# A transformer block on eight cores: masks in fp32r, norm rows by transposes, the first two V blocks weight by weight, gate biases loaded into the gates

**Profiler page.** How to read it: one execution, slowest core, us unless ns; L and a number is a source line. 1 busy time by engine, 2 the same in 40 slices (tenths; PEclk the granted TensorE clock), 3 DMA queues, 4 the chain that set the end, 5 groups by cost and what they waited for, 6 DMA issues and landing times.

```text
span 389.7 us, 4868 instructions; the slowest of 8 cores (384.5 to 389.7 us)
## 1 busy us (share of the span) xinstructions
PE 364.1 (93%) x1742; PEld 294.0 (75%) x1742; DVE 304.3 (78%) x358; ACT 256.0 (66%) x364; POOL 60.5 (16%) x59
## 2 busy tenths in 40 slices
PE   6699999999999779999998988999989999999994
PEld 6588878888889569988776767776777888888872
DVE  3765432855685967887799989999999999889983
ACT  1686532755544886877767897585679776777771
POOL 2489200000050440000223006000021000000001
PEclk9699999999999998999999999999999999999999
DMA  7999320750351477535538999999999999999921
GB/s 231 337 332 343 122 91 0 194 185 0 108 151 66 120 263 210 200 135 170 219 122 258 284 226 303 317 317 349 342 318 312 341 338 338 324 306 349 351 100 54
DMA packets 25544, 88.91 MB, mean 228 GB/s; under 512 B 2984, under 2 KB 3240, under 8 KB 25512
## 3 DMA queue, kind: packets, MB, share of 16 engines
q1 hardware_dynamic: 23616, 84.42, 66.9%
q10 hardware_dynamic: 1904, 4.18, 4.0%
HBM read 88.06 MB, written 0.52 MB: 227 GB/s over the span
## 4 chain that ended last, share of the span: by engine, by line
PE 52%; DVE 25%; ACT 8%; issue 7%; DMA 6%; ACTq 0%; SPq 0%; DVEq 0%; POOLq 0%; POOL 0%
DVE w_lo L979 11%; PE acc L1449 7%; PE acc L1455 7%; PE acc L1452 6%; PE acc L390 5%; PE acc L391 5%; PE acc L392 5%; DMA gate_bias<-in_b_branch 4%; PE wide L1432 3%; PE wide L1431 3%; PE wide L1437 3%; DVE fk L1060 2%; PE turn_ps L1535 2%; DMA raw<-in_weights 2%; ACT fk L835 2%
## 5 line engine op out<-in xcount | busy, mean ns | idle before, releaser
L979 DVE TENSOR_TENSOR w_lo<-raw,w_hi 128x1024 fp32r<-128x1024 f32 x54 | 68.0, 1280 | 12.5 <-ACT w_hi L750 12.1
L979 DVE TENSOR_TENSOR w_lo<-raw_keys,w_hi 128x1024 fp32r<-128x1024 f32 x49 | 61.8, 1284 | 3.8 <-ACT w_hi L750 3.1
L750 ACT ACTIVATE w_hi<-raw 128x1024 fp32r<-128x1024 f32 x56 | 57.5, 1055 | 4.3 <-DMA raw<-in_weights 3.9
L750 ACT ACTIVATE w_hi<-raw_keys 128x1024 fp32r<-128x1024 f32 x50 | 51.2, 1054 | 1.0 <-PE acc L1455 1.0
L390 PE MATMUL acc<-w_hi,xg 128*128 128x512 f32 (+1 forms) x80 | 31.2, 391 | 5.6 <-DVE w_lo L979 5.6
L391 PE MATMUL acc<-w_lo,xg 128*128 128x512 f32 (+1 forms) x80 | 31.0, 387 | 0.0
L392 PE MATMUL acc<-w_hi,xg 128*128 128x512 f32 (+1 forms) x80 | 30.8, 385 | 0.0
L979 DVE TENSOR_TENSOR w_lo<-raw_heads,w_hi 128x1024 fp32r<-128x1024 f32 x24 | 28.2, 1221 | 1.3 <-ACT w_hi L750 1.1
L1449 PE MATMUL acc<-w_hi,hT_hi 128*128 128x512 f32 x88 | 28.7, 407 | 0.0
L1455 PE MATMUL acc<-w_lo,hT_hi 128*128 128x512 f32 x88 | 27.7, 396 | 0.0
L1452 PE MATMUL acc<-w_hi,hT_lo 128*128 128x512 f32 x84 | 26.5, 396 | 0.0
(11 more groups left out here) (236 smaller groups left out, 863.0 us busy)
## 6 DMA issues: line engine op xcount, KB each, us to landing
raw<-in_weights SPq DMA_DIRECT2D x56, 512.0 KB, 8.7
raw_keys<-in_weights SPq DMA_DIRECT2D x50, 512.0 KB, 18.3
raw_heads<-in_weights SPq DMA_DIRECT2D x24, 512.0 KB, 18.7
raw_tail<-in_weights SPq DMA_DIRECT2D x10, 512.0 KB, 19.0
raw<-in_x_rows SPq DMA_DIRECT2D x8, 512.0 KB, 13.0
x_in<-in_x_blocks SPq DMA_DIRECT2D x6, 512.0 KB, 12.5
gate_bias<-in_b_branch ACTq DMA_DIRECT2D x6, 256.0 KB, 8.7
x_in<-in_x_blocks SPq DMA_DIRECT2D x4, 256.0 KB, 8.7
```

The source lines that it names most:

```text
L750: act.activation(out, in_, ACT.Copy).then_inc(signal, 1)
L979: dve.tensor_tensor(out, whole, f32(high), ALU.subtract).then_inc(signal, 1)
```

**Starting point.**

| | before |
|---|---|
| times, two runs | 389.71 and 419.75 us, median 404.73 us |
| the profiled execution's own time | 391.57 us |
| its span, slowest core (core 3); all cores | 389.7 us; 384.5 to 389.7 us |
| busy: TensorE, VectorE, ScalarE, GpSimd | 364.1, 304.3, 256.0, 60.5 us |
| chain that ended last: TensorE, VectorE, ScalarE, issue, DMA | 52%, 25%, 8%, 7%, 6% |
| moved by DMA | 88.91 MB, mean 228 GB/s |
| mean granted TensorE clock of the cores | 0.985 to 0.994 |

**Task.**

```python
h = rmsnorm(x, g_mix_pre)
z = h @ w_in                                  # fq, fk, fv, flog, sq, sk, sv, mq, glog
logf = jax.nn.log_sigmoid(flog + b_fgate)
y_fox = fox_attention(fq, fk, fv, logf) @ w_o_fox            # 8 heads x 64, causal, cumulative forget bias
y_swa = swa_sink_attention(rope(sq), rope(sk), sv, sinks) @ w_o_swa   # chunk mask over 128+128 keys
y_mem = memory_cross_attention(mq, rmsnorm(mem, g_mem), w_mem_kv) @ w_o_mem
gates = jax.nn.sigmoid(glog + b_branch).reshape(b, s, 3, 1024)
merged = gates[:, :, 0] * y_fox + gates[:, :, 1] * y_swa + gates[:, :, 2] * y_mem
x = x + rmsnorm(merged @ w_out, g_mix_post)
h = rmsnorm(x, g_ffn_pre)
a, c = jnp.split(h @ w_ffn_in, 2, axis=-1)
x = x + rmsnorm((jax.nn.silu(a) * c) @ w_ffn_out, g_ffn_post)
```

**Patch.**

- The causal and band masks, and the identity that they are multiplied by, are held in fp32r and no longer in bf16. The band mask is held as one value for each chunk of 64 keys and is spread by the access pattern.
- The rows of norm factors are made by TensorE transposes of a column that is spread by its access pattern; the eight (and for the memory two) VectorE instructions that built diagonals, and the matmuls with ones, are gone.
- V of blocks 0 and 1 is done in turns, weight piece by weight piece: both blocks for pieces 0 and 1, then for 2 and 3. A product waits for the high parts, then for the low part of x, then for that of the weight. The loads of x and of the weights are interleaved to match, block 2 is loaded in halves too, and the constant tables are loaded later, by SyncE's queue; only the 8 columns of `g_pre` are loaded first. The matmuls on ones go from 18 to 14.
- All biases of the gates are loaded at one point, in three transfers of 512 KB, into the places of the gates themselves, and no longer in six transfers of 256 KB through two buffers.

The diff, cut to its core:

```diff
@@ -56,7 +58,7 @@
 EARLY_UNITS = 6
-WARM_UP = 18
+WARM_UP = 14
...
@@ -155,34 +157,40 @@
-        self.add("x_scale", 0, 0)
-        self.add("x_scale", 0, 1)
-        self.add("x", 0, 0)
-        self.add("split", self.next_piece())
-        self.add("x", 0, 1)
-        for w in range(3):
-            self.add("split", self.next_piece())
-        for i, part in ((1, 0), (1, 1), (2, 0)):
+        fv = [self.next_piece() for _ in range(4)]
+        for i, part, w in ((0, 0, 0), (0, 1, 1), (1, 0, 2), (1, 1, 3)):
             self.add("x_scale", i, part)
-        for i in (1, 2):
-            self.add("x", i, 0)
+            self.add("x", i, part)
+            self.add("split", fv[w])
+        for part in range(2):
+            self.add("x_scale", 2, part)
+        pair = [self.group() for _ in range(2)]
+        for half in range(2):
+            if half:
+                for part in range(2):
+                    self.add("x", 2, part)
+                self.add("x_norm", 0)
+                self.add("x_root", 0)
+                self.add("x_scale", 3, 0)
+                self.add("tables")
+            turns = [(i, w) for i in range(2) for w in range(2)] if half == 0 else [(i, w) for w in (2, 3) for i in range(2)]
+            for i, w in turns:
+                self.add("v", i, pair[i], (fv[w],))
+        for i in range(1, 3):
+            self.add("x_norm", i)
+            self.add("x_root", i)
             if i == 1:
-                self.add("x", i, 1)
-            self.add("x_norm", i - 1)
-            self.add("x_root", i - 1)
-        self.add("x_scale", 3, 0)
-        self.add("x_norm", 2)
-        self.add("x_root", 2)
+                self.add("x", 3, 0)
         for i in range(NB):
             if i + 4 < NB:
                 self.add("x_scale", i + 4, 0)
-            if i == NB - 3:
-                self.add("diag")
-            g = self.group()
-            self.add("v", i, g)
+            g = pair[i] if i < 2 else self.group()
+            if i >= 2:
+                self.add("v", i, g, tuple(fv))
             self.add("v_keep", i, g)
             if i + 3 < NB:
-                self.add("x", i + 3, 0)
+                if i:
+                    self.add("x", i + 3, 0)
                 self.add("x_norm", i + 3)
...
@@ -436,8 +445,8 @@
     ident = const("ident")
-    ident_bf, tri_bf = (sb(n, [P, P], BF16) for n in ("ident_bf", "tri_bf"))
-    band_bf = sb("band_bf", [P, 2 * P], BF16)
+    ident_r, tri_r = (sb(n, [P, P], F32R) for n in ("ident_r", "tri_r"))
+    band_r = sb("band_r", [P, BAND_CHUNKS], F32R)
     ones = sb("ones", [P, P])
...
@@ -596,8 +604,8 @@
-        if i >= 2:
-            return [(i + 3, slice(0, KD))]
+        if i >= 3:
+            return [(i + 4, slice(0, KD))]
         return [(2 * i + 1 + part, slice(KD // 2 * part, KD // 2 * (part + 1))) for part in range(2)]
...
@@ -718,7 +726,17 @@
         for item in loads:
-            kind, i = item[:2]
+            kind = item[0]
+            if kind == "tables":
+                before_pre, after_pre = slice(0, SMALL["g_pre"][0]), slice(SMALL["g_pre"][1], SMALL["g_mem"][1])
+                sp.dma_start(small[:, before_pre], d["small"][:, before_pre]).then_inc(small_loaded, 16)
+                sp.dma_start(small[:, after_pre], d["small"][:, after_pre]).then_inc(small_loaded, 16)
+                sp.dma_start(small_early[:], d["small_early"]).then_inc(early_loaded, 16)
+                sp.dma_start(key_rows[:], d["key_rows"]).then_inc(rows_loaded, 16)
+                sp.dma_start(f_bias[:], d["b_fgate"]).then_inc(rows_loaded, 16)
+                sp.dma_start(sink[:], d["sinks"][0:1, :].to_broadcast([P, HEADS])).then_inc(sinks_loaded, 16)
+                continue
+            i = item[1]
             if kind == "x_t":
...
@@ -751,15 +769,8 @@
-        def load_gate_bias(n):
-            act.dma_start(gate_bias[:, n % 2, :], d["b_branch"][0:1, HALF * n:HALF * (n + 1)].to_broadcast([P, HALF]))\
-                .then_inc(bias_loaded[n % 2], 16)
-        act.dma_start(small[:], d["small"]).then_inc(small_loaded, 16)
-        act.dma_start(small_early[:], d["small_early"]).then_inc(early_loaded, 16)
-        act.dma_start(key_rows[:], d["key_rows"]).then_inc(rows_loaded, 16)
-        act.dma_start(f_bias[:], d["b_fgate"]).then_inc(rows_loaded, 16)
-        act.dma_start(sink[:], d["sinks"][0:1, :].to_broadcast([P, HEADS])).then_inc(sinks_loaded, 16)
+        g_pre_at = slice(*SMALL["g_pre"])
+        act.dma_start(small[:, g_pre_at], d["small"][:, g_pre_at]).then_inc(scale_loaded, 16)
...
@@ -781,11 +792,11 @@
-                    act.wait_ge(small_loaded, 16)
+                    act.wait_ge(small_loaded, 32)
                     act.wait_ge(early_loaded, 16)
-                    copy(ident_bf[:], const("ident"), ready)
-                    copy(tri_bf[:], const_early("tri"), ready)
-                    copy(band_bf[:], const_early("band"), ready)
+                    copy(ident_r[:], const("ident"), ready)
+                    copy(tri_r[:], const_early("tri"), ready)
+                    copy(band_r[:], const_early("band")[:, ::CHUNK], ready)
                     copy(sel[:], const("sel"), ready)
...
@@ -838,8 +849,10 @@
                 act.wait_ge(*used(plan.weights.index(("memv", 3))))
-                for n in range(2):
-                    load_gate_bias(n)
+                for n in range(3):
+                    two = slice(2 * n, 2 * n + 2)
+                    act.dma_start(gates[:, two, :].rearrange("p a n -> p (a n)"),
+                                  d["b_branch"][0:1, D * n:D * (n + 1)].to_broadcast([P, D])).then_inc(bias_loaded[n], 16)
             elif kind == "skv_keep":
...
@@ -848,11 +861,6 @@
                          rstd[:, m:m + 1])
-            elif kind == "gate_keep":
-                n, g, w = a
-                if 1 <= n < 5:
-                    act.wait_ge(*freed(plan.group_of[("gate", n - 1)][0]))
-                    load_gate_bias(n + 1)
             elif kind == "sigmoid":
...
@@ -948,7 +956,7 @@
                 act.wait_ge(*used(w))
-                act.activation(gate_bias[:, h, :], bank(g), ACT.Square,
+                act.activation(gates[:, h, :], bank(g), ACT.Square,
                                accum_out=stat[:, h:h + 1]).then_inc(m_squared, 1)
...
@@ -1020,11 +1027,6 @@
                            v[:, m, :, 0, :], acc_freed[g % ACC])
-            elif kind == "diag":
-                dve.wait_ge(rooted, NB)
-                for m in range(NB):
-                    dve.tensor_scalar(diag[:, m // 4, m % 4, :], ident, rstd[:, m:m + 1], None, ALU.mult)\
-                        .then_inc(diag_ready, 1)
             elif kind == "flog_keep":
...
@@ -1072,9 +1074,9 @@
                 dve.wait_ge(*used(w))
-                dve.wait_ge(bias_loaded[n % 2], 16 * (n // 2 + 1))
+                dve.wait_ge(bias_loaded[n // 2], 16)
                 dve.scalar_tensor_tensor(out=gates[:, n, :], in0=bank(g), scalar=rstd[:, OWN:OWN + 1],
-                                         in1=gate_bias[:, n % 2, :], op0=ALU.mult, op1=ALU.add)\
+                                         in1=gates[:, n, :], op0=ALU.mult, op1=ALU.add)\
                     .then_inc(acc_freed[g % ACC], 1)
...
@@ -1167,12 +1169,6 @@
                     mem_hi[:, 4 * t:4 * t + 4, :].rearrange("p k n -> p (k n)"), mem_lo_done)
-            elif kind == "mem_diag":
-                dve.wait_ge(k_lo_done, 8)
-                dve.wait_ge(mem_rooted, 2)
-                for n in range(2):
-                    dve.tensor_scalar(mem_diag[:, n, :], ident, mem_rstd[:, n:n + 1], None, ALU.mult)\
-                        .then_inc(diag_ready, 1)
             elif kind == "memk_keep":
...
@@ -1277,7 +1273,7 @@
         pool.wait_ge(half_set, 1)
-        pool.wait_ge(small_loaded, 16)
+        pool.wait_ge(scale_loaded, 16)
         for kind, *a in steps:
...
@@ -1368,7 +1366,7 @@
                     mm = pe.matmul(wide[:, h, :], sel[:, n:n + 1].to_broadcast([P, P]), key_bias[:, cut], start=False, stop=(h == 0))
-                mm = pe.matmul(wide[:, 1, HALF - P:HALF], ident_bf[:], tri_bf[:], start=False, stop=True)
+                mm = pe.matmul(wide[:, 1, HALF - P:HALF], ident_r[:], tri_r[:], start=False, stop=True)
             elif branch == "swa":
...
@@ -1378,7 +1376,8 @@
                             start=True, stop=False)
-                    mm = pe.matmul(out, ident_bf[:], band_bf[:], start=False, stop=True)
+                    mm = pe.matmul(out.rearrange("p (c t) -> p c t", t=CHUNK), ident_r[:],
+                                   band_r[:].unsqueeze(2).to_broadcast([P, BAND_CHUNKS, CHUNK]), start=False, stop=True)
             else:
...
@@ -1464,6 +1463,12 @@
+        def row_of(out, factors):
+            for i in range(factors.shape[1]):
+                mm = pe.transpose(out[:, P * i:P * (i + 1)], factors[:, i:i + 1].to_broadcast([P, P]), ident)
+            return mm
         pe.wait_ge(ready, 1)
...
@@ -1478,27 +1483,33 @@
```

(63 more changed lines are left out.)

**Forecast.** Four places have their own limits: TensorE waiting for data at the start, the chain's row matmuls and memory diagonals, VectorE's bias wait. 2.2 + 0.85 + 0.9 + 1.9 - 0.4 = 5.4 us off about 390.6: 385.2 us, within 379 to 392.

**After the run.** New time over old: 0.9884, so faster.

The changed kernel takes 385.41 us in the median of 11 runs, the kernel before 390.89 us in the median of 10. The ratio is 0.9884, with a 95% interval of 0.9838 to 0.993: 4.5 us faster (2.7 to 6.3 us), and within 2%. Two runs of the kernel before (399.84 and 419.75 us) and one of the changed kernel (416.68 us) ran in a slower state, and the ratio, here and in the experiments, is of the means of the others (390.72 and 386.19 us).

What follows compares the result with a forecast made beforehand.

Steps and rivals of the forecast that it cites:

- The start: Start of the V stage: high parts alone 1.2 us sooner, first weight piece about a microsecond sooner; 2.2 us, kept.
- The slow clock: TensorE at 15 to 20 us: 0.58 of its clock, costing 2.1 us, stays because of idle before first product.
- The rows of norm factors by transposes and not by matmuls with ones: On the chain: two row matmuls take 1.72 us, eight transposes took 0.87 us elsewhere, so 0.85 us go.
- The memory's diagonals: VectorE's diagonals of the memory are on the chain with 1.11 us; 0.9 us of gain counted.
- The gate biases: At the gates: 15.90 us transfer on the chain, VectorE idle only 1.9 us; loading earlier gives 1.9 us.
- The masks: Masks held in fp32r: a cost of under half a microsecond, taken as 0.4 us in the sum.
- The way to the other side: TensorE waits for halves of x, low clock lasts longer, early biases delay attention weights: about 393 us; no separate chance.

**Why the prediction came out right, and where its steps did not.**

Forecast were 385.2 us and a range of 379 to 392 us, most likely within 2%. Measured were 385.41 us and a ratio of 0.9884 (0.9838 to 0.993). The gain is 4.5 us by the ratio, and 5.4 us were forecast. That the totals agree so closely is partly luck: terms that were too large and too small offset each other, and single runs of the changed kernel lie between 383.6 and 389.0 us.

**The main cause of the gain is the new start of the V stage.** With it alone the kernel had a ratio of 0.9928 (0.9901 to 0.9956), against 0.9884 for everything. The first product of V begins on the high parts as soon as they are there, and the first weight piece lands sooner. On the mean of eight cores the first product came at 8.83 us and not at 12.65 us, and the forget stage, which closes the V stage, at 74.28 us and not at 77.19 us. In whole runs the mean span of the cores fell by 3.5 us with the new start alone and by 4.7 us with everything; with the rows and diagonals alone it fell by 2.0 us, with the biases alone by 0.5 us, and with the masks alone not at all. These add up to more than 4.7 us, so they share a part. One such part shows: a wait of VectorE of 0.5 us in the attention is gone on all cores with the new start alone and also with the rows alone.

- *The start, forecast as 2.2 us kept (the first product no longer waits for the low part of the first weights, and they land sooner): it gave 2.9 us, or 2.5 us against the mean of three profiles with the old V stage.* The mechanism was right, its size too small. The error lay in "about a microsecond" for the sooner landing: loading the constant tables late, with nothing else changed, moved the first product by 1.9 us and the forget stage by 1.4 to 1.8 us. The forecast also missed the other side: it said TensorE is full from there on, but a TensorE that begins 3.8 us sooner catches up with its supply. With the new start alone it idles 1.56 us in the stage and not 0.55 us; in the whole change it is 2.43 us, and the further 0.8 us are the wait for a bank told below. So about half of what the sooner first product brought went back in gaps.
- *The slow clock, forecast to stay: it shrank.* 2.10 us were lost to it before and 1.24 us after (mean of the cores of one execution each). With four more matmuls on ones ahead, the clock stayed at its full level on cores 0 to 3, and the forget stage still did not come sooner there (74.62 against 73.95 us), while TensorE's idle time rose from 2.55 to 3.07 us. That fits a stage whose pace is set by the supply of split weights and inputs; it is argued from one execution of each.
- *The rows of norm factors by transposes and not by matmuls with ones, forecast as 0.85 us in the V stage: they gave nothing there.* This step failed. TensorE's work did shrink by 0.8 us, but the next product of V waits for an accumulator bank that ScalarE and VectorE are still emptying. From the row products to the next product it is 1.78 us before and 1.79 us with the rows changed alone, and this wait, 0.7 to 0.8 us, stands on all eight cores with the rows alone and in the whole change. The chain showed TensorE as its last link; the bank was due just as that link ended.
- *The memory's diagonals, forecast as 0.9 us: 1.1 us.* The shortest distance from the forget stage to the first maximum fell from 55.0 to 53.9 us, with the rows changed alone and in the whole change. Not forecast: from the first maximum to the first gate it is 0.6 us less in both.
- *The gate biases, forecast as 1.9 us: 0.8 us on the mean of cores.* The step read the slowest core of one execution. Four cores of eight waited there for a transfer, 0.7 to 1.9 us; the others did not, and in other executions it was none to three. All cores now take at most 38.5 us from the first gate to the last, where the slowest took 40.4 us. The biases alone gave a ratio of 0.9976 (0.9949 to 1.0003). It was right not to book the 15.90 us that the chain shows for that transfer: VectorE had other work meanwhile.
- *The masks, forecast to cost 0.4 us: no difference* (ratio 1.0013, 0.9988 to 1.0038, with the masks in fp32r alone; the interval does not exclude 0.4 us).
- *The way to the other side* (gaps at the start, and bias loads that delay weights): gaps came, 1.9 us more of them, of which 0.8 us by the rows, and smaller than the gain. The longer stretch at the low clock did not come, and the delay did not: with the biases alone the first gate was no later.

What stays open: the distance from the forget stage to the first maximum lies by core mostly either near 55.0 or near 56.6 us with the memory's diagonals, and near 53.9 or 55.5 us without. Its mean fell by 1.7 us where the removed work is 1.1 us, since the longer distance is on five cores of the kernel before and on two of the changed one. That share changes between executions (five of eight in the changed kernel with 18 matmuls on ones), so the further 0.6 us need not be a gain. Open is also what holds up the one core that made four of ten runs of the changed kernel some 4 us longer than the others.

**What to carry to other kernels.**

Look at what shares the DMA engines with the very first transfer: half a megabyte of tables, not read before 31.9 us (but for 4 KB), cost 1.9 us at the first product. When a TensorE step is shortened, ask which bank or buffer the next step needs and when it comes free; if that is the same moment, the saving is zero, however clearly the chain names TensorE. Read a wait on all cores, and of more than one execution, before booking it, and book the idle time, not the length of the transfer on the chain. Between equal V stages of three kernels the mean of eight cores moved by 0.8 us.

**What the runs showed of the hardware that was not expected.**

- The weight load of each of the eight bf16 causal mask products began about 0.3 us after the load ahead of it had ended (2.4 us in all). With the mask in fp32r this gap is gone, though the load takes 188 ns and not 96 ns. The Trainium skill ("TensorE: Matmul & The Clock Gate", Weight-path perf modes) says that the fast weight load is on for 128 weights of a type that is not FP32. The two load times agree. Neither the gap nor the shorter load reached the products: the mask's product starts 0.24 us behind the one ahead of it in both forms.
- The band mask's product over 256 columns took 283 ns in bf16 and 377 ns in fp32r with its columns spread by the access pattern; the next product started 0.21 and 0.31 us behind it. The type alone does not account for that: in the kernel before, the 96 products of the memory, fp32r over 256 columns without such a spread, took 282 to 291 ns on the mean. The spread alone was not tried.
